# Another order of the first blocks and of the first loads in a fused decoder layer

**Trace summary.** How to read it: one execution, slowest core, us unless ns; L and a number is a source line. 1 busy time by engine, 2 the same in 40 slices (tenths; PEclk the granted TensorE clock), 3 DMA queues, 4 the chain that set the end, 5 groups by cost and what they waited for, 6 DMA issues and landing times.

```text
span 1283.1 us, 18869 instructions; the slowest of 8 cores (1276.5 to 1283.1 us)
## 1 busy us (share of the span) xinstructions
PE 1185.2 (92%) x6396; PEld 612.6 (48%) x6396; DVE 646.6 (50%) x848; ACT 403.8 (31%) x687; POOL 186.3 (15%) x210
## 2 busy tenths in 40 slices
PE   2898999999989999998998989999985899999997
PEld 1343444444455666444564434444432456666443
DVE  3132221231299898766225899998555522222232
ACT  4386311224412211255544313211344421111111
POOL 0200001241161000001010470000023300000000
PEclk9898999999999999999999999999997999999998
DMA  8799743369624344237937826342255796444121
GB/s 234 122 202 200 146 77 60 134 134 198 115 50 83 67 70 79 83 109 139 193 55 188 206 50 115 69 83 65 99 131 148 178 192 128 66 76 74 66 98 65
DMA packets 41626, 149.11 MB, mean 116 GB/s; under 512 B 5120, under 2 KB 5760, under 8 KB 41504
## 3 DMA queue, kind: packets, MB, share of 16 engines
q0 software_dynamic: 22736, 81.96, 38.6%
q1 hardware_dynamic: 18512, 65.80, 15.7%
q10 hardware_dynamic: 288, 0.14, 0.0%
HBM read 203.40 MB, written 27.65 MB: 180 GB/s over the span
## 4 chain that ended last, share of the span: by engine, by line
PE 77%; DVE 7%; DMA 6%; issue 5%; ACT 4%; POOL 0%; DVEq 0%; SPq 0%; ACTq 0%; POOLq 0%
PE psg L457 25%; PE psu L462 25%; PE psd L495 21%; DMA sb_stg<-xp 4%; PE psd L542 3%; PE psd L517 2%; ACT sb_xn L688 2%; DVE sb_xb L915 1%; DMA xr<-sb_stg 1%; DVE sb_stg L888 1%; DVE sb_xa L915 1%; DVE sb_xb L918 1%; PE pst L554 1%; DMA sb_stg<-xr 1%; DVE sb_sg L953 1%
## 5 line engine op out<-in xcount | busy, mean ns | idle before, releaser
L495 PE MATMUL psd<-sb_w,sb_h 128*128 128x512 bf16 (+1 forms) x1496 | 328.1, 380 | 4.3 <-DVE sb_stg L888 4.3
L862 DVE TENSOR_TENSOR sb_h<-psu,sb_sg 128x368 bf16<-128x368 f32 (+1 forms) x220 | 131.7, 599 | 272.3 <-PE psu L462 258.3
L655 ACT ACTIVATE sb_sg<-psg 128x368 f32<-128x368 f32 (+1 forms) x220 | 115.6, 525 | 430.3 <-PE psg L457 413.9
L495 PEld LDWEIGHTS psd<-sb_w,sb_h 128*128 128x128 bf16 (+1 forms) x1496 | 148.0, 99 | 177.6 <-issue 7.8
L462 PE MATMUL psu<-sb_xb,sb_w 128*128 128x368 bf16 x1200 | 212.4, 320 | 7.1 <-DVE sb_h L862 7.1
L457 PE MATMUL psg<-sb_xb,sb_w 128*128 128x368 bf16 x1200 | 212.3, 320 | 5.0 <-ACT sb_sg L664 4.6
L457 PE MATMUL psg<-sb_xa,sb_w 128*128 128x512 bf16 x800 | 194.1, 386 | 17.1 <-ACT sb_xa L696 11.1
L462 PE MATMUL psu<-sb_xa,sb_w 128*128 128x512 bf16 x800 | 192.4, 384 | 4.2 <-DVE sb_h L862 4.2
L688 ACT ACTIVATE sb_xn<-sb_stg 128x1024 bf16<-128x1024 f32 (+1 forms) x68 | 71.7, 1054 | 312.0 <-DVE sb_stg L888 281.4
L462 PEld LDWEIGHTS psu<-sb_xb,sb_w 128*128 128x128 bf16 x1200 | 117.4, 98 | 78.9 <-issue 10.5
L457 PEld LDWEIGHTS psg<-sb_xb,sb_w 128*128 128x128 bf16 x1200 | 117.2, 98 | 75.4 <-issue 6.0
(11 more groups left out here) (90 smaller groups left out, 619.2 us busy)
## 6 DMA issues: line engine op xcount, KB each, us to landing
sb_w<-wgu POOLq DMA_DIRECT2D x88, 512.0 KB, 11.6
sb_w<-wd POOLq DMA_DIRECT2D x44, 512.0 KB, 5.1
xr<-sb_stg SPq DMA_DIRECT2D x32, 512.0 KB, 5.1
sb_stg<-xr SPq DMA_DIRECT2D x32, 512.0 KB, 4.3
sb_stg<-xp SPq DMA_DIRECT2D x30, 512.0 KB, 9.0
yp<-sb_stg SPq DMA_DIRECT2D x15, 512.0 KB, 2.6
sb_w<-win POOLq DMA_DIRECT2D x12, 512.0 KB, 14.4
sb_w<-wout POOLq DMA_DIRECT2D x8, 512.0 KB, 17.5
```

Source lines behind the costliest of these rows:

```text
L495: ins = e.matmul(psd[DNO[x] % 2][0:rows, :], lhsT=h[:, j, c0:c0 + rows], rhs=flat_w(n0, flat), start=(j == 0), stop=(j == JC - 1))
L655: e.activation(out=dst[:, 0:N], in_=psg[UNIT_NO[u] % 2][:, 0:N], func=AF.Silu).then_inc(a_g.s, 1)
L862: e.tensor_tensor(out=h[:, j, c0:c0 + N], in0=psu[UNIT_NO[u] % 2][:, 0:N], in1=sg_t[k][:, 0:N], op=ALU.mult).then_inc(v_un.s, 1)
```

**Timings so far.**

| what | value |
|---|---|
| time, median of 3 runs | 1283.68 us (1282.8 to 1287.3) |
| the profiled execution's own time, and its span | 1284.65 us, 1283.1 us (core 3, the slowest) |
| spans of the 8 cores | 1276.5 to 1283.1 us |
| TensorE busy | 1185.2 us, 92% |
| VectorE, ScalarE, GpSimd busy | 646.6, 403.8, 186.3 us |
| mean granted TensorE clock, core 3 | 0.977 of full speed |
| software queue (casting weight loads) | 81.96 MB, 38.6% of 16 DMA engines' span |
| hardware queue (tokens, gains, stores) | 65.80 MB, 15.7% |

**Task.**

```python
def rmsnorm(x, g):
    xf = x.astype(jnp.float32)
    y = xf * lax.rsqrt(jnp.mean(xf * xf, axis=-1, keepdims=True) + EPS)
    return (y * g.astype(jnp.float32)).astype(x.dtype)

def swiglu(x, wg, wu, wd):
    return (jax.nn.silu(x @ wg) * (x @ wu)) @ wd

def hybrid_layer(x, conv_prev, pool_prev, pos0, ...):
    x = x + 0.5 * swiglu(rmsnorm(x, g1), w1g, w1u, w1d)
    h = rmsnorm(x, gm)
    z = h @ w_in + b_in
    u = z[..., :C_CONV] * jax.nn.sigmoid(z[..., C_CONV:2 * C_CONV])
    ...
    c = depthwise_causal_conv(u_ext, w_dw, b_dw)
    c = jax.nn.silu(layernorm(c, ln_g, ln_b))
    ...
    q = multiscale_pool(p_ext, pos0, w_pool, pool_scale)
    x = x + jnp.concatenate([c, q], axis=-1) @ w_out + b_out
    x = x + 0.5 * swiglu(rmsnorm(x, g2), w2g, w2u, w2d)
    return x, u_ext[:, -CONV_HIST:], p_ext[:, -POOL_HIST:]
```

**Modification.** ScalarE copies blocks 0 to 3 one after the other before it takes up block 4, and then prepares and copies blocks 4 to 7 in turn, ahead of the first silu. TensorE transposes blocks 4 and 5 after unit (0,0) and 6 and 7 after unit (1,0), not all four after (1,0). Blocks 8 to 16 are prepared two weight pieces later (j = 5 to 13, transposed and copied at j = 6 to 14). The second weight piece is issued when block 5 has landed, and pieces 2 to 11 when block 7 has landed, not when its deviation is done. The load of block 8 waits for the up matmuls of unit (0,1).

```diff
--- before.py
+++ after.py
@@ -592,12 +592,13 @@
             for b in range(4):
                 transpose(("n1", b))
             for j, t in gu_order(0, 0):
-                if (j, t) == (0, 1):
-                    for b in range(4, 8):
-                        transpose(("n1", b))
                 gate_up(0, 0, j, t)
-                if t == 1 and 4 <= j < 13:
-                    transpose(("n1", 4 + j))
+                if t == 0 and j < 2:
+
+                    transpose(("n1", 4 + 2 * j))
+                    transpose(("n1", 5 + 2 * j))
+                if t == 1 and 6 <= j < 15:
+                    transpose(("n1", 2 + j))
             down_phase(0, 0)
             for t in range(3):
                 gate_up(0, 1, 0, t)
@@ -793,17 +794,18 @@
                 deviation(("n1", b))
             for b in range(4):
                 evacuate(("n1", b))
-                deviation(("n1", b + 4))
+            deviation(("n1", 4))
+            for b in range(4, 7):
+                deviation(("n1", b + 1))
+                evacuate(("n1", b))
+            evacuate(("n1", 7))
             e.wait_ge(d_const.s, d_const.total())
             for j, t in gu_order(0, 0):
                 silu(0, 0, j, t)
-                if (j, t) == (0, 0):
-                    for b in range(4, 8):
-                        evacuate(("n1", b))
-                if t == 0 and 3 <= j < 12:
-                    deviation(("n1", 5 + j))
-                if t == 1 and 4 <= j < 13:
-                    evacuate(("n1", 4 + j))
+                if t == 0 and 5 <= j < 14:
+                    deviation(("n1", 3 + j))
+                if t == 1 and 6 <= j < 15:
+                    evacuate(("n1", 2 + j))
             down_phase(0, 0)
             for t in range(3):
                 silu(0, 1, 0, t)
@@ -1043,8 +1045,8 @@
                 normalise(("n1", b))
             for j, t in gu_order(0, 0):
                 hidden(0, 0, j, t)
-                if t == 0 and 3 <= j < 12:
-                    normalise(("n1", 5 + j))
+                if t == 0 and 5 <= j < 14:
+                    normalise(("n1", 3 + j))
             e.wait_ge(d_gb2.s, d_gb2.at("gm"))
             down_phase(0, 0)
             for t in range(3):
@@ -1158,8 +1160,10 @@
 
 
             e.wait_ge(*x_landed(("n1", 1)))
-            cast_load(2)
-            e.wait_ge(a_sd.s, a_sd.at(("n1", 7)))
+            cast_load()
+            e.wait_ge(*x_landed(("n1", 5)))
+            cast_load()
+            e.wait_ge(*x_landed(("n1", 7)))
             cast_load(NW - 2)
             e.dma_start(out=usext[:, :, :, :].rearrange("p c s n -> p (c s n)"), in_=sconv_t[:, :], max_dma_last_dim=8192).then_inc(d_cast.s, 16)
             e.dma_start(out=wpool_b[:, :, :].rearrange("p g n -> p (g n)"), in_=wpool[:, :]).then_inc(d_cast.s, 16)
@@ -1250,6 +1254,9 @@
                     e.wait_ge(v_xn.s, v_xn.at(("d1", NB - 1)))
                     e.dma_start(out=gb2[:, :], in_=gains["gf"][:, :]).then_inc(d_gb2.s, 16)
                 store(n)
+                if n + NSTG == VNO["n1", 8]:
+
+                    e.wait_ge(pe_u.s, pe_u.at(("f0", 0, 0, 1)))
                 load(n + NSTG)
             e.wait_ge(v_un.s, v_un.at(("z", 1, 3, 2)))
             e.dma_start(out=ncp[:, :], in_=utail[:, :, :].rearrange("p c n -> p (c n)")).then_inc(d_new.s, 16)
```

**Estimate beforehand.** The prediction took TensorE to be bound by ScalarE's list where the change acts, and after about 46 us by its own matmuls. It summed 1283.7 - 8.5 - 6 = 1269 us, range 1262 to 1277.

**Outcome.** Run time went down by 0.53%.

The kernel after takes 1277.88 us (median of 11 runs) against 1283.84 us before (11 runs). The ratio is 0.9947, 95% interval 0.9936 to 0.9957: faster by 0.53%, about 6 us where 15 were forecast, and outside the forecast range by less than 1 us.

What follows compares the result with a forecast made beforehand.

Steps and rivals of the forecast that it cites:

- The start: Up to the steady matmuls: copying blocks 0 to 3 in a row starts them near 37.5 us, not 46.30; 8.5 us gained.
- The stall: Near 118 us, ScalarE's wait for a token block and TensorE's idling: nearly all taken away, 6 us on the slowest core.
- The two terms: Earlier steady matmuls, 8.5 us, and less waiting for a token block near 118 us, 6 us, both subtracted from 1283.7 us.
- The way to a slower kernel: At j = 5 to 8, held-back blocks 8 to 11 land late, plus a late first piece: about 1292 us.
- Everything behind keeps the gain: Behind the start and the stall: dense matmul work, which should keep the gain of 8.5 and 6 us.

**Why the prediction came out too low.**

**Main cause of the outcome.** The kernel got 6 us faster, of 1284, because steady matmuls (from the first ones on token blocks 4 to 7) begin 10.1 us earlier on the mean core, at 37.54 and not 47.64 us. ScalarE copies blocks 0 to 3 without waiting for later blocks between them, and prepares 4 to 7 between TensorE's first two units. With the old order of blocks 0 to 7 put back and the rest of the change kept, the start was at 44.35 us, so the order is worth 6.8 of the 10.1; with the old issue of the weight pieces put back alone it was at 38.2. The gain is 6 and not 10 because 2.4 us were lost again in the first gate and up phase (156.05 to 158.42 us from the first steady matmul to the first down matmul), where TensorE still stalls once for a late token block; the other 1.6 can't be told from scatter. In the time the new order brings nothing beside that stall: with the old order put back the kernel had no stall and was no slower.

**The start: right, and somewhat small.** The prediction put the first unit near 20 us and the steady matmuls near 37.5, for 8.5 us (its own two figures, 46.30 and 37.5, are 8.8 apart). Measured on the mean core: 20.5 and 37.5, for 10.1. The seven other cores before began later than the one whose rows were read (46.3 us, the others up to 48.7).

**The stall: wrong, and the step that failed.** Near 118 us ScalarE waits for a token block, and TensorE then for ScalarE. The prediction said that weight pieces issued near 24 us, block 8 held back, and the later group two pieces later "should take nearly all of this away", 6 us on the slowest core. The pieces did go out at 24.48 us, and the DMA engines, busy to 0.27 from 28 to 38 us before, were full there (1.02). The stall stayed, 6.99 us of idle TensorE on the slowest core after against 6.08 before, and grew from 4.1 to 5.2 us in the mean; on all eight cores, not four, the matmuls behind it ran at the lower clock. So the term was worth nothing. Two things were missed:

- The stall was put down to a general backlog, but the block that was late, block 14, stands on its own queue behind six transfers of 2.8 MB together (the next gain, the output bias, and tables and states for later), issued 7 us before it. Its load had 25.0 us between issue and the moment when ScalarE was ready for it, both before and after, because both ends were moved by two weight pieces together. On the slowest cores it took 34.2 us before and 35.4 after. With the six transfers behind the token loads, blocks landed in 9.8 us and the stall was gone on all cores. So edited, the kernel before took 0.9951 of its time, and the kernel after 0.9884 of the time of before.
- While both queues have work they send as many packets each (902 against 900 before, 888 against 901 after), and the tokens' queue gets 41 to 42% of the engines' time, however long the other queue's line is. So halving that line (a weight piece issued at 80 to 90 us landed in 17.6 us, not 34.5) gave nothing as long as it didn't empty. With four pieces fewer asked for ahead and the six transfers left in place, it ran short (261 packets against 819), block 14 landed in 23.1 us on the slowest core, the stall was gone, and the kernel took 0.9875.

**The two terms were added as if they were independent.** They aren't. With the old order of blocks 0 to 7 and the rest of the change kept, the start was 6.8 us later and the following stretch 7.8 us shorter, with no stall on any core, at 0.9924 of the time of before, no slower than the whole change (0.9947). An earlier start brings the six transfers forward too, to 81.6 us in the mean after against 88.0 with the old order, and by the packet counts they meet a weight queue that is still full. So what the new order gains at the start is paid back within 100 us, unless one of the two conditions of the stall is taken away.

**That the time missed the range by less than 1 us is partly luck.** The start was 1.6 us better than its term. The stall, forecast at 6 us less, cost 2.4 us more.

**The way to a slower kernel** was several stalls at the held blocks 8 to 11, and a late weight piece at the start. The stalls didn't come: these blocks landed in 15.5 to 16.9 us (median of each core), and on every core ScalarE's only wait for a block from 60 us to the first down matmul was that for block 14. The waits for the first two weight pieces did come, but small, 0.5 to 4.6 us in sum per core. They grew to 8.4 us on one core with the load of block 8 not held and the later blocks prepared two pieces earlier, where steady matmuls began at 44.7 us there and the whole took 0.9959.

**Everything behind keeps the gain**: right within the scatter of one profiled execution, 1076.2 us before and 1077.7 after from the first down matmul to the end.

**What to carry to other kernels.**

Before an engine's late load is put down to bandwidth, list what was issued on its own queue ahead of it, and compare the time from its issue to its use with its time to landing: moving both ends of a load together leaves that time as it was. Transfers that nobody needs for 100 us belong behind the loads that somebody waits for; here moving six of them together turned a gain of 0.5% into one of 1.2%. When a change moves the work of an engine forward against a stream of prefetches, check what else comes forward with it.

**What was not expected of the hardware.**

The time to landing of a load did not follow the length of the other queue's line. Weight pieces issued at 60 to 80 us took 37 to 46 us to land before and 20 to 27 after, and block 14 took 29.5 to 34.9 us before and 31.2 to 35.4 after; before, the core with the longest line (45.5 us) had the shortest landing. It fell to 16 to 25 us only when that line ran short. Equal packet counts fit this: what matters is whether the other queue has work, not how much.

A short stall isn't free of the clock. Core 3 of the kernel after idled 2.8 us, and its next 8 matmuls took 3.37 us where 8 at full clock take 1.89; four cores of the kernel before idled 1.4 to 3.5 us and kept the full clock. So the idle time alone doesn't tell which of the two happens, and what does stays open here.
